# Depthwise convolution as products with banded weights, operands re-laid through memory

### Which function is being tuned?

```python
u = glu_a * jax.nn.sigmoid(glu_g)
ext = jnp.concatenate([buf.astype(u.dtype), u], axis=1)        # buf: the 30 rows before
out = lax.conv_general_dilated(ext, w[:, None, :], window_strides=(1,), padding='VALID',
                               dimension_numbers=('NWC', 'WIO', 'NWC'), feature_group_count=u.shape[-1])
cv = jax.nn.silu(layernorm(out + b, g_ln, b_ln))               # width 31, 1024 channels
y_b = (cv * jax.nn.silu(z_b)) @ w_b_out
merged = jax.nn.sigmoid(g_a) * y_a + jax.nn.sigmoid(g_b) * y_b
x = x + merged @ w_o
```

### What does the change do?

The convolution of 128 channels becomes 8 groups of 16 channels x 8 phases of time: partition (channel, phase) holds every eighth position, and a product with a 128x128 weight matrix, block-diagonal over the 16 channels, sums over the eight phases. Five such products, shifted by one column (eight positions) each, cover the 31 taps, over 128 columns a group. u is written by phase, stored to memory and reloaded with (channel, phase) on partitions; the result (co) is stored and reloaded into cv in channel order, by phase within a channel. Samples have products of 16 columns with the same weights. The weights are built by VectorE in two halves of 128x2560 elements for each 128 channels, from taps and past samples that GpSimd's queue loads for each group of channels. z_b and y_b are read and written through views by phase, and the g_b products of channels 4 to 6 move ahead of the statistics. The blocks of the first half become 384, 384 and 320 columns wide.

```diff
...
         def conv(hf, c):
-            pe.wait_ge(*v_wc.ge(hf, c))
-            pe.wait_ge(*e_rep[c % 2].ge(hf, c))
-            w = wc[c % 2]
-            for b, (c0, n) in enumerate(cbs(hf)):
-                p = ps.take(pe, "conv", hf, c, b)
-                for q in range(8):
-                    rows = 96 if q == 7 else 128
-                    for i in range(4):
-                        src = rep[c % 2][0:rows, i, c0 + q:c0 + q + n] if b < 2 else rep_s[c % 2][0:rows, i, q * 16:q * 16 + 64]
-                        ins = pe.matmul(p[32 * i:32 * i + 32, 0:n], lhsT=w[0:rows, i * 8 + q, :], rhs=src, start=(q == 0), stop=(q == 7))
-                ins.then_inc(*g_conv.up(hf, c, b))
-                ps.give(("conv", hf, c, b), a_cv, hf, c, b)
+            k = c % 2
+            pe.wait_ge(*e_rep[k].ge(hf, c))
+            if hf == 0:
+                pe.wait_ge(*o_sb.ge(c))
+                ps_s = ps.take(pe, "conv", hf, c, 2)
+            for h in H:
+                p = ps.take(pe, "conv", hf, c, h)
+                pe.wait_ge(*v_wc.ge(hf, c, h))
+                for i in range(4):
+                    g = 4 * h + i
+                    for b in range(5):
+                        w = wc[h][:, i * 5 + b, :]
+                        ins = pe.matmul(p[:, i * 128:(i + 1) * 128], lhsT=w, rhs=rep[k][:, g, 4 - b:132 - b], start=(b == 0), stop=(b == 4))
+                        if hf == 0:
+                            ins = pe.matmul(ps_s[:, g * 16:(g + 1) * 16], lhsT=w, rhs=rep_s[k][:, g, 4 - b, :], start=(b == 0), stop=(b == 4))
+                ins.then_inc(*g_conv.up(hf, c, h))
+                ps.give(("conv", hf, c, h), a_co, hf, c, h)
+            if hf == 0:
+                ps.give(("conv", hf, c, 2), v_cos, c)
...
+            for c in (4, 5, 6):
+                gb(c)
 
             for b, (c0, n) in enumerate(BL[hf]):
                 p = ps.take(pe, "stat", hf, b)
                 if b == 0:
-                    pe.wait_ge(*v_sq.ge(hf, 7, len(cbs(hf)) - 1))
+                    pe.wait_ge(*v_sq.ge(hf, 7))
                 for c in range(8):
                     pe.matmul(p[0:64, 0:n], lhsT=ones_b[:, 0:64], rhs=cv[:, c, c0:c0 + n], start=(c == 0), stop=(c == 7))
                     ins = pe.matmul(p[64:128, 0:n], lhsT=ones_b[:, 0:64], rhs=sq[:, c, c0:c0 + n], start=(c == 0), stop=(c == 7))
                 ins.then_inc(*g_stat.up(hf, b))
                 ps.give(("stat", hf, b), v_var, hf, b)
-            for c in (4, 5, 6):
-                gb(c)
...
             def cv_copy(c):
-                for b, (c0, n) in enumerate(cbs(hf)):
-                    act.wait_ge(*g_conv.ge(hf, c, b))
-                    A(out=cv[:, c, c0:c0 + n], in_=ps.of("conv", hf, c, b)[:, 0:n], func=AF.Identity, bias=bdwT[:, c:c + 1]).then_inc(*a_cv.up(hf, c, b))
+                if hf or c >= 2:
+                    act.wait_ge(*e_co[c % 2].ge(*((hf, c - 2) if c >= 2 else (0, 6 + c))))
+                for h in H:
+                    act.wait_ge(*g_conv.ge(hf, c, h))
+                    for i in range(4):
+                        g = 4 * h + i
+                        ins = A(out=co[c % 2][:, g, :], in_=ps.of("conv", hf, c, h)[:, i * 128:(i + 1) * 128], func=AF.Identity, bias=bdw[:, c * 8 + g:c * 8 + g + 1])
+                    ins.then_inc(*a_co.up(hf, c, h))
...
             for i in range(8 * nb):
                 c, b = divmod(i, nb)
                 c0, n = BL[hf][b]
+                m = min(n, 1024 - c0)
                 act.wait_ge(*g_zb.ge(hf, c, b))
                 if i >= 4:
                     act.wait_ge(*v_z.ge(hf, *divmod(i - 4, nb)))
-                A(out=zr[i % 4][:, 0:n], in_=ps.of("zb", hf, c, b)[:, 0:n], func=AF.Silu).then_inc(*a_zb.up(hf, c, b))
+                p = ps.of("zb", hf, c, b)
+                ins = A(out=phases(zr[i % 4][:, 0:m]), in_=by_phase(p[:, 0:m]), func=AF.Silu)
+                if m < n:
+                    ins = A(out=zr[i % 4][:, m:n], in_=p[:, m:n], func=AF.Silu)
+                ins.then_inc(*a_zb.up(hf, c, b))
...
-            def build_wc(c):
+            def build_wc(c, h):
+                if h == 0:
+                    dve.wait_ge(*e_tap[c % 2].ge(hf, c))
+                if c or hf:
+                    dve.wait_ge(*g_conv.ge(*((hf, c - 1, h) if c else (0, 7, h))))
+                TT(out=wc[h][:].rearrange("p t (c o) -> p t c o", c=16), in0=diag.rearrange("p (c o) -> p c o", c=16).unsqueeze(1).broadcast_to([128, 20, 16, 8]),
+                   in1=tap[c % 2][:, :, h, :].unsqueeze(2).broadcast_to([128, 20, 16, 8]), op=ALU.mult).then_inc(*v_wc.up(hf, c, h))
+
+            def conv_s(c):
+                dve.wait_ge(*g_conv.ge(0, c, 1))
                 if c >= 2:
-                    dve.wait_ge(*g_conv.ge(hf, c - 2, len(cbs(hf)) - 1))
-                STT(out=wc[c % 2][:], in0=E32.unsqueeze(1).broadcast_to([128, 32, 32]), scalar=0.5, in1=wtap[:, c, :].unsqueeze(2).broadcast_to([128, 32, 32]),
-                    op0=ALU.mult, op1=ALU.mult).then_inc(*v_wc.up(hf, c))
+                    dve.wait_ge(*e_co[c % 2].ge(0, c - 2))
+                TT(out=co_s[c % 2][:], in0=ps.of("conv", 0, c, 2)[:, 0:128].rearrange("p (g s) -> p g s", g=8), in1=bdw[:, c * 8:c * 8 + 8].unsqueeze(2).broadcast_to([128, 8, 16]),
+                   op=ALU.add).then_inc(*v_cos.up(c))
+            if hf == 0:
+                for k in range(2):
+                    dve.memset(rep[k][:, :, 0:4], 0.0)
+                    dve.memset(ur[k][:, 1088:1152], 0.0)
...
+                if j >= 3 and hf == 0:
+                    conv_s(j - 3)
                 if j:
                     og(j - 1)
-                    build_wc(j - 1)
+                if j >= 2:
+                    build_wc(j - 2, 0)
...
-                    p = ps.of("glu", hf, j, 1, b)
-                    STT(out=ur[j % 2][:, c0:c0 + n], in0=sg[k % 2][:, 0:n], scalar=1.0, in1=p[:, 0:n], op0=ALU.add, op1=ALU.mult).then_inc(*v_u.up(hf, j, b))
+                    p, m = ps.of("glu", hf, j, 1, b), min(n, 1024 - c0)
+                    ins = STT(out=phases(ur[j % 2][:, 0:1024])[:, :, c0 // 8:(c0 + m) // 8], in0=by_phase(sg[k % 2][:, 0:m]), scalar=1.0, in1=by_phase(p[:, 0:m]), op0=ALU.add, op1=ALU.mult)
+                    if m < n:
+                        ins = STT(out=ur[j % 2][:, 1024:1088], in0=sg[k % 2][:, m:n], scalar=1.0, in1=p[:, m:n], op0=ALU.add, op1=ALU.mult)
+                    ins.then_inc(*v_u.up(hf, j, b))
+                    if b == 0 and j >= 2:
+                        build_wc(j - 2, 1)
...
-                for b, (c0, n) in enumerate(cbs(hf)):
-                    dve.wait_ge(*a_cv.ge(hf, c, b))
-                    TT(out=sq[:, c, c0:c0 + n], in0=cv[:, c, c0:c0 + n], in1=cv[:, c, c0:c0 + n], op=ALU.mult).then_inc(*v_sq.up(hf, c, b))
-                if c == 5:
+                if c == 2:
+                    for h in H:
+                        build_wc(7, h)
+                    if hf == 0:
+                        conv_s(6)
                     og(7)
+                if c == 6 and hf == 0:
+                    conv_s(7)
+                dve.wait_ge(*e_cv[c % 4].ge(hf, c))
+                TT(out=sq[:, c, 0:nt], in0=cv[:, c, 0:nt], in1=cv[:, c, 0:nt], op=ALU.mult).then_inc(*v_sq.up(hf, c))
...
-            for _ in range(3 * nb):
+            for _ in range(nb + 1):
                 ln(left.pop(0))
             for i in range(8 * nb):
                 c, b = divmod(i, nb)
                 c0, n = BL[hf][b]
+                m = min(n, 1024 - c0)
                 if left:
                     ln(left.pop(0))
                 dve.wait_ge(*a_zb.ge(hf, c, b))
-                dve.wait_ge(*a_sl.ge(hf, c, b))
-                TT(out=cv[:, c, c0:c0 + n], in0=cv[:, c, c0:c0 + n], in1=zr[i % 4][:, 0:n], op=ALU.mult).then_inc(*v_z.up(hf, c, b))
+                dve.wait_ge(*a_sl.ge(hf, c, nb - 1))
+                cp = phases(cv[:, c, 0:1024])[:, :, c0 // 8:(c0 + m) // 8]
+                ins = TT(out=cp, in0=cp, in1=phases(zr[i % 4][:, 0:m]), op=ALU.mult)
+                if m < n:
+                    ins = TT(out=cv[:, c, 1024:1088], in0=cv[:, c, 1024:1088], in1=zr[i % 4][:, m:n], op=ALU.mult)
+                ins.then_inc(*v_z.up(hf, c, b))
...
+            def load_tap(c):
+                if c >= 2:
+                    pool.wait_ge(*v_wc.ge(hf, c - 2, 1))
+                pool.dma_start(out=tap[c % 2][:].rearrange("p a b c -> p (a b c)"), in_=tap_d[c]).then_inc(*e_tap[c % 2].up(hf, c))
+
+            def load_sb(c):
+                if c >= 2:
+                    pool.wait_ge(*g_conv.ge(0, c - 2, 1))
+                pool.dma_start(out=rep_s[c % 2][:, :, 0:4, :], in_=sbuf_d[c].rearrange("p (g m s) -> p g m s", g=8, m=4)).then_inc(*e_sb[c % 2].up(c))
+
+            def twice(c):
+                pool.wait_ge(*e_sb[c % 2].ge(c))
```

(147 more changed lines are left out.)

66 lines of the change are left out of this document (33 added, 33 removed).

### What did one profiled run look like?

The page is one execution under the profiler, slowest core; times in us unless marked ns, Lnnn a source line. Parts: engine busy times, 40 slices in busy tenths (PEclk is TensorE's granted clock), DMA queues, the critical chain, the costliest instruction groups (busy, mean ns, idle before and its releaser), DMA issues.

```text
span 899.6 us, 17284 instructions; the slowest of 8 cores (885.9 to 899.6 us)
## 1 busy us (share of the span) xinstructions
PE 856.1 (95%) x6034; PEld 458.0 (51%) x6088; DVE 488.8 (54%) x865; ACT 380.6 (42%) x742; POOL 135.6 (15%) x199
## 2 busy tenths in 40 slices
PE   4899999999999999999999999999998999999995
PEld 1446666656555566664444444555544444444542
DVE  3659316444428543664597780564553765236568
ACT  2472445554468404432357324554543850210244
POOL 2400001010020102110274000110100000000045
PEclk9999999999999999999999999999999999999998
DMA  8997537877873598958426768678778169964004
GB/s 219 181 129 138 95 73 145 163 149 144 148 104 57 108 200 159 225 131 205 82 107 161 139 179 181 181 169 181 177 175 161 54 194 175 207 126 94 1 24 164
DMA packets 46568, 128.36 MB, mean 143 GB/s; under 512 B 13122, under 2 KB 16450, under 8 KB 40339
## 3 DMA queue, kind: packets, MB, share of 16 engines
q0 software_dynamic: 11360, 57.64, 38.7%
q1 hardware_dynamic: 35124, 69.61, 28.2%
HBM read 161.55 MB, written 25.02 MB: 207 GB/s over the span
## 4 chain that ended last, share of the span: by engine, by line
PE 76%; DMA 13%; DVE 4%; issue 3%; ACT 2%; SPq 1%; POOL 0%; DVEq 0%; ACTq 0%; POOLq 0%
PE ps L306 45%; PE ps L315 18%; DMA u_d<-ur 5%; PE ps L390 4%; DMA gss<-Sout 4%; PE pst L342 2%; DMA rep<-u_d 2%; DMA slab<-wslab 2%; PE ps L670 2%; PE ps L572 1%; DVE za L1055 1%; DVE ur L1090 1%; PE ps L409 1%; PE ps L513 1%; SPq L1356 1%
## 5 line engine op out<-in xcount | busy, mean ns | idle before, releaser
L306 PE MATMUL ps<-hA,slab 128*128 128x352 bf16 (+2 forms) x1469 | 241.8, 322 | 4.5 <-ACT sg L799 3.2
L306 PE MATMUL ps<-hB,slab 128*128 128x512 bf16 (+2 forms) x1062 | 225.4, 368 | 2.2 <-issue 1.0
L306 PEld LDWEIGHTS ps<-hA,slab 128*128 128x128 bf16 x1472 | 141.4, 98 | 96.7 <-issue 11.4
L306 PEld LDWEIGHTS ps<-hB,slab 128*128 128x128 bf16 x1088 | 104.9, 98 | 114.1 <-issue 4.7
L1226 POOL DMA_DIRECT2D slab<-wslab x48 | 28.4, 593 | 386.9 <-PE ps L306 303.7
L390 PE MATMUL ps<-rep,wc 128*32 128x512 bf16 (+1 forms) x1024 | 60.4, 389 | 5.9 <-DMA rep<-u_d 4.3
L306 PE MATMUL ps<-za,slab 128*128 128x352 bf16 (+2 forms) x317 | 58.1, 341 | 1.9 <-DVE Sout L991 1.8
L315 PE MATMUL ps<-slab,x1T 128*128 128x512 bf16 x250 | 58.0, 379 | 0.3
L315 PE MATMUL ps<-slab,mT 128*128 128x512 bf16 x248 | 57.0, 379 | 1.0 <-DVE mT L1179 0.5
L1230 POOL TENSOR_SCALAR small<-small 128x1 f32<-128x1 f32 (+3 forms) x51 | 26.4, 519 | 207.9 <-ACT on L810 153.6
L878 ACT ACTIVATE gT<-ps 128x352 bf16<-128x352 f32 (+2 forms) x40 | 20.7, 521 | 80.6 <-PE ps L306 80.3
(11 more groups left out here) (172 smaller groups left out, 1143.8 us busy)
## 6 DMA issues: line engine op xcount, KB each, us to landing
slab<-wslab POOLq DMA_DIRECT2D x48, 1024.0 KB, 12.1
rep<-u_d SPq DMA_DIRECT2D x48, 257.8 KB, 4.6
xt<-x_p SPq DMA_DIRECT2D x16, 512.0 KB, 9.4
S0f<-sgla SPq DMA_DIRECT2D x16, 512.0 KB, 7.8
gss<-Sout SPq DMA_DIRECT2D x16, 512.0 KB, 7.3
y_p<-xt SPq DMA_DIRECT2D x15, 512.0 KB, 2.7
rep<-u_d SPq DMA_DIRECT2D x16, 257.5 KB, 5.9
xa<-x_p SPq DMA_DIRECT2D x8, 512.0 KB, 14.9
```

The lines of the kernel that those rows point to most:

```text
L306: ins = pe.matmul(p[:, 0:n], lhsT=sl[:, k * 512 + off:k * 512 + off + 128], rhs=src[:, k, c0:c0 + n], start=(k == 0), stop=(k == 7))
```

### How long did it take before?

| | |
|---|---|
| time, median of 3 runs | 900.17 us (900.14 to 1018.0) |
| profiled execution's own span | 899.6 us, slowest of 8 cores (885.9 to 899.6) |
| TensorE matmul busy | 856.1 us, 95% |
| VectorE busy | 488.8 us, 54% |
| ScalarE busy | 380.6 us, 42% |
| DMA packets, bytes | 46568, 128.36 MB |
| chain that ended last, by engine | PE 76%, DMA 13%, DVE 4%, issue 3%, ACT 2% |

### What was predicted before the run?

The prediction took TensorE to bound the convolution stage. It summed 900 - 15 (products) + 15 (DMA packets) + 9 (last group's stall) + 13 (LayerNorm cover) = 922 us, 8 in 10 between 886 and 956.

### Did it help?

The edit cost 6.5% of the run time.

The changed kernel takes 958.36 us (955.7 to 960.6) against 900.16 us: ratio 1.0649, 95% interval 1.0622 to 1.0675. It is 58 us slower, where 22 were forecast. In some executions the cores of one half of the chip, or of both, show a lower granted clock and the time is longer (1018.0 us in one of four of the kernel before); all times here are medians over the others.

The account below looks back on a forecast made before the run.

Parts of the forecast that it names:

- TensorE saves 10 to 22 us on the products: Convolution products: 63.9 us before, 42 to 54 us after, a saving of 10 to 22; 15 in the sum.
- Small packets crowd the DMA engines through the loop of eight iterations: Convolution stage: 3,000 to 5,400 packets per channel group replace some 700 to 1,200; 0 to 30 us, 15 in the sum.
- The estimate of 30 to 40 ns for a small packet: DMA time of one small packet, estimated from the hardware queue's 115 ns mean by taking out the bytes.
- The 4 to 7 us more per group: Added DMA time per channel group of 14 us, on engines with 3 us to spare.
- The last group's trip stalls 3 to 6 us a half: Before the statistics: store, reload, store, reload, only partly covered by four gate products (14 us); 9 in the sum.
- Three gates moved ahead of the statistics cost the LayerNorm its cover: LayerNorm loses 10 us of TensorE work to hide under: 5 to 9 us a half, 13 in the sum.
- The larger weight builds fit into VectorE's slack: Larger banded-weight builds on VectorE should fit in its slack; no time added to the sum.
- Its other case: Strongest alternative: small packets overlap freely and reloads hide, leaving the TensorE saving against the LayerNorm stall alone, 893 us.

Follow-up runs that it names:

- the run with the four costs out: Changed kernel without the result's memory trip, gates back behind the statistics, y_b merge in plain columns, past samples doubled one step earlier: 894.45 us, ratio 0.9912.

### Why the prediction had the side right and the size wrong

Main cause of the 58 us: the change puts a second trip through memory behind the convolution, and in the first half the last of it meets bulk loads. With the result written straight to where it is used, without the trip and so in the wrong order of positions, the kernel took 929.8 instead of 958.4 us, 28.6 us less. More than half of that, 15.8 us, comes back when eight loads of decode states are merely held back until the result is in (942.6 us): a store of 256 KB that took 17.3 us to land beside seven state loads landed within 5.6 us without them. The rest of the 58 is work moved ahead of the statistics (16 us), a merge through a strided view (9) and a wait for GpSimd (9), less what the new products save.

Step by step, as the prediction had them:

- *TensorE saves 10 to 22 us on the products, 15 in the sum.* Held. In the second half 320 banded products take 20.2 us where the narrow ones took 31.0; in the first half, with 320 products of 16 columns interleaved, 28.5 against 31.5. That makes 14 us. A pair of a 128-column and a 16-column product with the same weights takes 0.081 us in the trace against 0.063 for a 128-column product alone.
- *Small packets crowd the DMA engines through the loop of eight iterations, 15 us.* Failed. The share of the engines in the loop fell, from 0.79 to 0.66 in the first half and from 0.77 to 0.69 in the second: the shifted copies that left were 1 MB a group, and their bytes cost more than the pieces that replaced them. The second half's loop became 6.0 us shorter. The first half's became 10.7 us longer, but taking the result's packets out left it as long (100.4 us), and in a run in which GpSimd also doubled the past samples one step earlier it was 1.8 us longer than in the kernel before. The estimate of 30 to 40 ns for a small packet is not contradicted: 23.5% of 16 engines over 954.6 us for 86,932 packets is a mean of 41 ns, large packets included. The error is in what leaves. The 4 to 7 us more per group come out about when the 700 to 1,200 packets that leave are priced like small ones; at the 115 ns that the prediction itself gave as the queue's mean they free an estimated 5 to 9 us a group.
- *The last group's trip stalls 3 to 6 us a half, 9 in all.* This is the term that was mis-sized: TensorE waited 17.6 us for it in the first half and 10.9 in the second, and without the trips the kernel was 28.6 us faster. Each trip was priced by a median landing, and the loads that another queue issues at that moment were not looked up. In the kernel before, they start at the same point (eight state loads at 254.2 us, when the last convolution is done), and the statistics start at 257.3 us without a wait, as nothing has to cross memory in between. The order of the stores did not help: with the last store issued right behind the one before it, instead of after that one's reload, it took 24.6 us to land instead of 9.7, and the kernel stayed at 961.2 us. The Trainium skill, "DMA: Bandwidth & Descriptors", section "Issuing engines are not separate DMA queues", says that transfers from the scalar, sync and GpSimd queues end up on the same 16 engines and interleave. The traces agree: the sync queue's store landed after 17.3 us with GpSimd's loads behind it and after 5.6 us with these held back.
- *Three gates moved ahead of the statistics cost the LayerNorm its cover, 5 to 9 us a half, 13 in all.* Held. The kernel before with that move alone took 916.2 us, 16 more.
- *The larger weight builds fit into VectorE's slack.* Held but for 3.5 us that TensorE waited for them: 32 builds of 1.48 us, 47.3 us in all against 19.5.
- *Not in the sum: two costs beside the convolution.* The merge of y_b reads and writes every eighth bf16 element; 512 columns take 2.63 us instead of 0.69, longer than the 1.7 us of the products that feed it, and in plain columns the kernel took 949.1 us, 9.2 less. And GpSimd doubled the past samples behind a wait for ScalarE's sums, so that the products waited 7.8 us; with this one step earlier (and other costs out) the first loop shrank by 8.9 us. Both can be read off the code of the change.

TensorE's lower clock is no cost of its own beside these: it came back when they were out. The same 2,880 products with weight slabs took 539.2 us in the changed kernel, at a mean clock of 0.965, and 530.2 us in the run with the four costs out, at 0.993. By these rows an estimated 9 us of the 58 are slower products, shared among the costs above.

The four costs add up: 28.6 + 16.0 + 9.2 leaves 904.6 us, and the run that also freed the doubling took 894.5 us, a further 10 us (13 by the ratios to the kernel before beside each run). That run is 0.9% faster than the kernel before (ratio 0.9912), but lacks the trip that puts the result in order. So the products themselves do win, by 6 to 8 us here and 14 by the trace, and everything put around them costs 64. The forecast had the direction and two of its terms right, and the crowding that did not come offset part of what it missed. Its other case, of the saving against the LayerNorm's loss alone, is 898 us by its own terms (900 - 15 + 13) and not 893. What the 1 to 4 us between 8.9 and 10 to 13 are was not settled, nor was the part of the second half's wait for Sout that remains with late state loads (8.4 us; that half's trip shares the engines with states as well, which no run separated).

### What carries over to other kernels?

A trip through memory at the end of a stage is priced by the landing time in that very stretch, and not by a median over the kernel: look at what every other queue issues in the 20 us around it, and move the bulk loads behind it before touching the order of one's own queue. When a product's layout changes, cost every later instruction that has to read or write through the new view; a VectorE merge that goes from hidden to slower than its producer (2.63 against 1.7 us here) is a new bound. And work moved forward to cover one wait is taken from the cover of the next; a run of the old kernel with that move alone prices it.

### What did the runs show of the hardware?

- VectorE's merge with bf16 in and out at a step of 16 bytes (its other operand in PSUM, in plain columns in both) takes 5.1 ns an element (2,628 ns for 512) against 1.3 in plain columns (686 ns). With the step on the reads only, as in the making of u, it is 2.1 ns (1,065 ns for 512). The Trainium skill, "SBUF — State Buffer", section "Door 1: The DMA port swizzle (why `[64,N]` ≈ `[32,N]`)", describes SBUF lines of 16 bytes, with a penalty for each access that goes to a new line. A step of eight bf16 meets a new line with each element, and with that the trace agrees, with 5.1 against 1.3 ns. The same section counts a stride of up to eight bf16 as free; here a step of eight was not, and the measurement decides.
- The last two stores of the first half, each 1,024 pieces of 256 bytes, landed within 5.6 and 3.6 us with the state loads held back (DMA share 0.72 from 264 to 275 us). With state loads behind them one landed after 17.3 us (share 1.00 from 264 to 280 us), and in the run with the stores first one after 24.6 us (0.94 from 264 to 296 us).
- TensorE's granted clock stood at 1.00 from the first half's loop to its statistics in the kernel before (218.7 to 257.3 us). In the changed kernel it was 1.00 from 264 to 280 us, where TensorE was busy 14.2 of 16 us, and 0.50 from 281 to 292 us, where it ran no product. The statistics products of 384 columns that followed came in pairs every 0.32 us against 0.16 before, which is the lower of its two levels, 1.2 and 2.4 GHz; those of 320 columns from 301.0 us on came every 0.14 us, at the higher.
